# Each expert's weights loaded in two transfers, gate and up columns apart from down columns

## The chip, the cores and the metric

The kernel runs on all 8 cores of one Trainium2 chip. Each core computes 2048 of the 2 x 8192 output positions on its own. The metric is the device time of the slowest core in microseconds (us).

## The reference

A trunk of two layers. Layer 0 adds a short convolution and then a mixture of experts, layer 1 adds sliding-window attention and then a mixture of experts. The expert part is what matters here:

```
logits -> 1 group of 4, then the top 2 of its 8 experts, for every token
for e in range(32):
    hdn = silu(t @ w_gate[e]) * (t @ w_up[e])       # 1024 -> 256
    out = out + (hdn * combine[:, e:e+1]) @ w_down[e]  # 256 -> 1024
```

## The kernel before

The span has four stages: the convolution of layer 0 with its routing (to about 430 us), the experts of layer 0 (to about 803 us), the attention of layer 1 with its routing (to about 1337 us), and the experts of layer 1 with the final norm behind them. The change lies in the two expert stages, `phase_moe`.

Tokens are sorted by expert into slots of a DRAM tensor `xs`, 160 slots for each of 32 experts. A block "m" is one expert with its 160 slots. Tokens past the 160th of an expert go to overflow blocks "o" of 128 slots; there are 33 in layer 0 and 31 in layer 1, the most that any routing could need, and where the routing needs fewer the rest run on nothing: their row numbers lie out of bounds and the indirect loads skip those rows. `seq` lists the blocks: after the first few m and o take turns.

One expert's weights are 128 partitions x 6144 columns of bf16, 1.5 MB: columns 0 to 2047 gate, 2048 to 4095 up, 4096 to 6143 down. They lie in three slots of `arena` in turn (`g % 3`), so the load for expert i+3 may begin when expert i is done. An overflow block's weights are gathered by row number into two buffers in turn, `arena[:, 3]` and `wov`, when the block before the last has used them (`load_wo`).

There are two ways for an expert's weights. In the stages before, POOL's queue copies 16 or 17 experts of the layer from the f32 input `wcat` into the bf16 DRAM tensor `wb` (`COPIED`: 0, 1, 2 and most odd ones); SyncE (SP) issues their loads on its hardware queue (`load_copied`). The others are loaded by POOL (GpSimd) on its software queue straight from `wcat`, with the cast (`load_w`).

The order around the change:

- TensorE, `moe_pe`: for each block k, gate and up products of block k+1 (`GU_pe`, L1008), the transpose of block k+3 (L971), down products of block k (`DN_pe`, L1031). `GU_pe` begins with a wait for the block's whole weights. It raises `up` at its end, `DN_pe` raises `down`.
- SP, `moe_sp`: for each m block k, the row loads of the m block at k+3 (L888, L890), the write of `ym` (L905, after `ymc`), the load of expert i+3 if it is a copied one (after `down` of block k, L589), the write of `yh` (L910).
- POOL, `moe_pool`: for each block, the gather of rows for an o block ahead (`xo`, L159); in an m block with i+3 not copied the load of expert i+3 after `down` (L583), but where an o block follows, that load is put off into the o block (`late`), behind `load_wo`; in an o block `load_wo` (after `down` of that block), the late load, and the scatter of `yo` (L163) after `y67`.

All of POOL's transfers share one software queue and all of SP's one hardware queue; both run on the core's 16 DMA engines.

## Time and profile before

| | |
|---|---|
| time, median of 3 runs | 1776.75 us (1771.78 to 1777.12) |
| the profiled execution | 1793.17 us, span of its slowest core (core 3) 1792.0 us |
| spans of the 8 cores | 1748.6 to 1792.0 us |
| busy share of the span, core 3 | PE 71%, PEld 55%, DVE 47%, ACT 42%, POOL 40% |
| DMA, core 3 | 314.59 MB, mean 176 GB/s |
| DMA queues, core 3 | software q0 178.10 MB, 56.0% of 16 engines; hardware q1 134.33 MB, 21.9% |

PE is TensorE's matmuls, PEld its weight loads. The times in the views count from the span's start. "<-" in a wait names what ended it; `sb_arena<-wcat` is an expert's weights, `sb_wov<-wcat,sb_o_rw` and `sb_arena<-wcat,sb_o_rw` are an overflow block's, `sb_arena<-wb` those of a copied expert. PEclk is the granted clock of TensorE as a share of full speed. GB/s is what was written by the DMA engines, so a load with a cast from f32 reads twice that.

### The profile page before, as it was taken

To read this page: it belongs to the slowest core of one execution; us is meant where nothing else is said; L and a number is where in the kernel's file an instruction comes from. 1 tells how busy PE (TensorE), PEld (TensorE's weight loads), DVE (VectorE), ACT (ScalarE), POOL (GpSimd) and SP (SyncE) were. 2 spreads that over 40 slices of the span, in tenths; PEclk is the share of its full clock that TensorE was granted. 3 is DMA by queue.
4 is the path that set the end of the run, shared out by engine and by line. 5 is a ranking of instruction groups with operands and counts; after the bars stand their busy time and mean duration, and the time that the engine had idled before them with its cause. 6 is when DMAs were issued, how large, how long until landed. Compare 5 with 4: busy or idle time off the path is not lost.

```text
span 1792.0 us, 33939 instructions; the slowest of 8 cores (1748.6 to 1792.0 us)
## 1 busy us (share of the span) xinstructions
PE 1281.2 (71%) x11490; PEld 989.8 (55%) x11490; DVE 850.9 (47%) x1947; ACT 744.9 (42%) x1197; POOL 718.9 (40%) x889
## 2 busy tenths in 40 slices
PE   3998999864667776871567886778736787788553
PEld 2787788753555564651334555555534566666442
DVE  2567567655222222221357778777552222222277
ACT  2454344432333333332367766666412333333253
POOL 2011432234323223223687667654242233232377
PEclk9899899967888888895678888888758899998855
DMA  9998998963999899779878544435446799999695
GB/s 164 236 141 189 166 128 132 176 120 89 199 224 217 207 221 205 183 212 197 159 139 150 119 112 104 85 75 106 123 154 165 206 247 242 245 252 242 188 314 191
DMA packets 99756, 314.59 MB, mean 176 GB/s; under 512 B 35779, under 2 KB 46403, under 8 KB 89172
## 3 DMA queue, kind: packets, MB, share of 16 engines
q0 software_dynamic: 54336, 178.10, 56.0%
q1 hardware_dynamic: 45252, 134.33, 21.9%
q8 instruction: 96, 1.57, 0.4%
q14 instruction: 72, 0.59, 0.1%
HBM read 566.13 MB, written 163.58 MB: 407 GB/s over the span
## 4 chain that ended last, share of the span: by engine, by line
PE 37%; DMA 25%; DVE 14%; issue 10%; POOL 8%; ACT 4%; DVEq 1%; another core or an unknown queue 0%; POOLq 0%; ACTq 0%; SPq 0%
DMA sb_wov<-wcat,sb_o_rw 11%; PE psb L1008 9%; PE psb L679 6%; DMA sb_arena<-wcat 5%; PE psb L1031 5%; DMA sb_arena<-wcat,sb_o_rw 5%; PE psb L386 4%; PE psb L1350 4%; PE psb L691 2%; PE psb L971 2%; DMA sb_arena<-w_in 2%; PE psb L298 2%; PE psb L1401 1%; POOL sb_y L159 1%; DMA sb_y<-ys,sb_slot 1%
## 5 line engine op out<-in xcount | busy, mean ns | idle before, releaser
L1116 DVE TENSOR_TENSOR sb_hd<-psb,sb_sil 128x256 bf16<-128x256 f32 (+1 forms) x128 | 58.6, 458 | 493.1 <-PE psb L1008 443.7
L1008 PE MATMUL psb<-sb_xT,sb_arena 128*128 128x160 bf16 x2048 | 176.7, 252 | 66.8 <-DMA sb_arena<-wcat 63.8
L679 PE MATMUL psb<-sb_xnA,sb_arena 128*128 128x256 bf16 (+1 forms) x1728 | 206.4, 282 | 20.7 <-DVE sb_xnA L778 12.1
L1008 PEld LDWEIGHTS psb<-sb_xT,sb_arena 128*128 128x128 bf16 x2048 | 164.2, 107 | 92.6 <-issue 91.7
L679 PEld LDWEIGHTS psb<-sb_xnA,sb_arena 128*128 128x128 bf16 x1728 | 171.0, 105 | 46.2 <-issue 22.6
L1031 PE MATMUL psb<-sb_arena,sb_hd 128*128 128x512 bf16 (+1 forms) x640 | 163.2, 385 | 0.6 <-ACT sb_yo L1078 0.3
L1074 ACT ACTIVATE sb_yh<-psb 32x1024 f32<-32x1024 f32 x64 | 64.8, 1012 | 169.2 <-PE psb L1031 166.5
L1064 ACT ACTIVATE sb_sil<-psb 128x256 f32<-128x256 f32 (+1 forms) x128 | 52.7, 412 | 181.3 <-PE psb L1008 171.6
L1055 ACT ACTIVATE sb_xT<-psb 128x1024 bf16<-128x1024 bf16 x64 | 65.6, 1024 | 143.7 <-PE psb L971 137.7
L159 POOL DMA_INDIRECT sb_xo<-xs,sb_o_rx x64 | 65.8, 1028 | 142.9 <-PE psb L971 115.8
L1008 PE MATMUL psb<-sb_xU,sb_wov 128*128 128x128 bf16 x1024 | 74.9, 241 | 64.4 <-DMA sb_wov<-wcat,sb_o_rw 64.3
L1008 PEld LDWEIGHTS psb<-sb_xU,sb_wov 128*128 128x128 bf16 x1024 | 70.3, 109 | 76.9 <-issue 74.2
L163 POOL DMA_INDIRECT xs<-sb_xr,sb_slot x66 | 70.3, 1065 | 87.1 <-DVE sb_slot L484 44.5
L159 POOL DMA_INDIRECT sb_wov<-wcat,sb_o_rw x32 | 32.1, 1002 | 163.0 <-PE psb L1031 146.2
L578 POOL DMA_DIRECT2D wb<-wcat x99 | 53.3, 546 | 99.2 <-PE psb L679 99.0
L159 POOL DMA_INDIRECT sb_arena<-wcat,sb_o_rw x32 | 32.1, 1002 | 151.2 <-PE psb L1031 131.6
L1031 PEld LDWEIGHTS psb<-sb_arena,sb_hd 128*128 128x128 bf16 (+1 forms) x640 | 54.1, 99 | 68.6 <-issue 31.8
L163 POOL DMA_INDIRECT ys<-sb_yo,sb_o_rx x64 | 64.7, 1012 | 66.5 <-ACT sb_yo L1078 36.8
L1008 PE MATMUL psb<-sb_xU,sb_arena 128*128 128x128 bf16 x1024 | 68.5, 230 | 32.0 <-DMA sb_arena<-wcat,sb_o_rw 31.8
L159 POOL DMA_INDIRECT sb_y<-ys,sb_slot x66 | 72.1, 1093 | 43.0 <-PE psb L1411 22.3
L1008 PEld LDWEIGHTS psb<-sb_xU,sb_arena 128*128 128x128 bf16 x1024 | 64.9, 104 | 42.3 <-issue 37.5
L1350 PE MATMUL psb<-sb_xq,sb_arena 128*128 128x256 bf16 x512 | 71.7, 301 | 22.8 <-DVE sb_rp L1535 9.7
(209 smaller groups left out, 2920.2 us busy)
## 6 DMA issues: line engine op xcount, KB each, us to landing
wb<-wcat POOLq DMA_DIRECT2D x99, 512.0 KB, 10.6
sb_arena<-wb SPq DMA_DIRECT2D x33, 1536.0 KB
sb_arena<-wcat POOLq DMA_DIRECT2D x31, 1536.0 KB
ys<-sb_ym SPq DMA_DIRECT2D x64, 512.0 KB
sb_xg<-xs SPq DMA_DIRECT2D x64, 256.0 KB
xs<-sb_zrow SPq DMA_DIRECT2D x1, 10240.0 KB, 121.0
sb_h<-xT POOLq DMA_DIRECT2D x8, 1024.0 KB, 34.0
ys<-sb_yh SPq DMA_DIRECT2D x64, 128.0 KB
```

The costliest lines, as they stand in the source:

```text
L159: return nc.gpsimd.indirect_dma_start(out=out, out_offset=None, in_=src, in_offset=bass.IndirectOffsetOnAxis(ap=idx, axis=0), bounds_check ...
L163: return nc.gpsimd.indirect_dma_start(out=dst, out_offset=bass.IndirectOffsetOnAxis(ap=idx, axis=0), in_=src, in_offset=None, bounds_check ...
L386: mm = nc.tensor.matmul(ps[:, 3584 + 64 * b:3584 + 64 * b + 36], lhsT=B["x32"][:, c, 128 * b:128 * b + 128], rhs=B["wr"][:, c, :], start=( ...
L578: nc.gpsimd.dma_start(out=dst, in_=src).then_inc(S("cp%d%d" % (l, i % 4)), 16)
L679: mm = nc.tensor.matmul(ph(bank, half, n), lhsT=wcol(j, c, part), rhs=xn[ti % 2][:, c, :n], start=(c == 0), stop=(c == NCH - 1))
L1008: mm = nc.tensor.matmul(ps[:, bank * 512 + f * n:bank * 512 + (f + 1) * n], lhsT=w_[:, col:col + 128], rhs=x_[:, c, 0:n], start=(c == 0), ...
L1031: mm = nc.tensor.matmul(ps[0:b - a, (bank + half) * 512:(bank + half + 1) * 512], lhsT=hd[G % 2][:, f, a:b], rhs=w_[:, col:col + 512], sta ...
L1055: nc.scalar.activation(out=xT[gm(l, i) % 5][:, :, 0:128], in_=ps[:, (n % 2) * 512:(n % 2) * 512 + 512].bitcast(BF16).rearrange("p (c x) -> ...
L1064: nc.scalar.activation(out=sil[G % 2][:, :, 0:n], in_=ps[:, 1024:1024 + 2 * n].rearrange("p (f x) -> p f x", f=2), func=AF.Silu).then_inc( ...
L1074: nc.scalar.activation(out=yh[g % 2][:], in_=ps[0:T2, 3072:4096], func=AF.Copy).then_inc(S("y67"), 1)
L1116: nc.vector.tensor_tensor(out=hd[G % 2][:, :, 0:n], in0=ps[:, 1536:1536 + 2 * n].rearrange("p (f x) -> p f x", f=2), in1=sil[G % 2][:, :, ...
L1350: mm = nc.tensor.matmul(ph(4, half, n), lhsT=w3[:, c, col + half * 128:col + half * 128 + 128], rhs=x_[:, c, :n], start=(c == 0), stop=(c ...
```

## The change

The weights of an m block are loaded in two transfers: part 0, columns 0 to 4095 (1 MB, gate and up), and part 1, columns 4096 to 6143 (0.5 MB, down). Each has its own semaphore (`w`/`wx` for the software queue, `wc`/`wd` for the hardware queue). Part 0 of expert i+3 is issued after `up` of expert i, part 1 where the whole load was issued before. On POOL, part 0 isn't put off: where an o block follows, it is issued in the m block, ahead of `load_wo`, and only part 1 is late. On SP, part 0 stands ahead of the `ym` write. `GU_pe` waits for part 0 alone, and `DN_pe` waits for part 1. Overflow blocks' gathers stay whole; both `wait_weights` of an o block wait for the same count of the same semaphore, of which the second adds nothing.

```diff
--- before.py
+++ after.py
@@ -127,7 +127,7 @@
         def S(name):
             if name not in made:
                 fresh = name.rstrip("0123456789") in SOFT or not spare
-                if name.startswith("fy"):
+                if name.startswith(("fy", "wx")):
                     made[name] = loaded.pop()
                 else:
                     made[name] = es.enter_context(nc.semaphore(name)) if fresh else spare.pop()
@@ -577,22 +577,24 @@
             dst, src = [w[l][e * 128:(e + 1) * 128, :].rearrange("p f -> (p f)")[a:a + PIECE] for w in (wb_d, wcat_d)]
             nc.gpsimd.dma_start(out=dst, in_=src).then_inc(S("cp%d%d" % (l, i % 4)), 16)
 
-        def load_w(l, e):
-
-            g = gm(l, e)
-            nc.gpsimd.dma_start(out=arena[:, g % 3, :], in_=wcat_d[l][e * 128:(e + 1) * 128, :]).then_inc(S("w%d" % (g % 3)), 16)
-
-        def load_copied(l, e):
-
-            g, i = gm(l, e), COPIED[l].index(e)
+        PART = [slice(0, 4096), slice(4096, 6144)]
+
+        def load_w(l, e, part):
+
+            g, cols = gm(l, e), PART[part]
+            nc.gpsimd.dma_start(out=arena[:, g % 3, cols], in_=wcat_d[l][e * 128:(e + 1) * 128, cols]).then_inc(S(("w%d", "wx%d")[part] % (g % 3)), 16)
+
+        def load_copied(l, e, part):
+
+            g, i, cols = gm(l, e), COPIED[l].index(e), PART[part]
             sp.wait_ge(S("cp%d%d" % (l, i % 4)), 48 * (i // 4 + 1))
-            nc.sync.dma_start(out=arena[:, g % 3, :], in_=wb_d[l][e * 128:(e + 1) * 128, :]).then_inc(S("wc%d" % (g % 3)), 16)
-
-        def weights_at(l, e):
+            nc.sync.dma_start(out=arena[:, g % 3, cols], in_=wb_d[l][e * 128:(e + 1) * 128, cols]).then_inc(S(("wc%d", "wd%d")[part] % (g % 3)), 16)
+
+        def weights_at(l, e, part):
 
             g = gm(l, e)
             mine = [x for x in range(g + 1) if x % 3 == g % 3 and (x % NE in COPIED[x // NE]) == (e in COPIED[l])]
-            return "wc%d" % (g % 3) if e in COPIED[l] else "w%d" % (g % 3), 16 * len(mine)
+            return (("wc%d", "wd%d") if e in COPIED[l] else ("w%d", "wx%d"))[part] % (g % 3), 16 * len(mine)
 
 
         nc.gpsimd.dma_start(out=h[:, :, x_cols(0)], in_=xT3[:, :, x_cols(0)]).then_inc(S("x0"), 16)
@@ -642,7 +644,8 @@
                                       in_=zrow[:].bitcast(U16).unsqueeze(1).to_broadcast([128, 32 * CAP // 128, D])).then_inc(S("zero"), 16)
                     for e in range(3):
                         sp.wait_ge(S("jval"), NS - 8 + 2 * e + 2)
-                        load_copied(0, e)
+                        load_copied(0, e, 0)
+                        load_copied(0, e, 1)
 
                 def conv_pool():
                     for j in range(8):
@@ -872,9 +875,9 @@
                         return arena[:, gm(l, i) % 3, :]
                     return arena[:, 3, :] if go(l, i) % 2 == 0 else wov[:, :]
 
-                def wait_weights(kind, i):
+                def wait_weights(kind, i, part):
                     if kind == "m":
-                        name, n = weights_at(l, i)
+                        name, n = weights_at(l, i, part)
                         pe.wait_ge(S(name), n)
                     else:
                         pe.wait_ge(S("wo%d" % (go(l, i) % 2)), 16 * (go(l, i) // 2 + 1))
@@ -901,11 +904,14 @@
                         kind, i = seq[k]
                         if kind == "m":
                             g = gm(l, i)
+                            if i + 3 < NE and i + 3 in COPIED[l]:
+                                sp.wait_ge(S("up"), G0 + k + 1)
+                                load_copied(l, i + 3, 0)
                             sp.wait_ge(S("ymc"), g + 1)
                             nc.sync.dma_start(out=ys[i * 128:(i + 1) * 128, :], in_=ym[g % 2][:].bitcast(I32)).then_inc(S("ym%d" % (g % 2)), 16)
                             if i + 3 < NE and i + 3 in COPIED[l]:
                                 sp.wait_ge(S("down"), G0 + k + 1)
-                                load_copied(l, i + 3)
+                                load_copied(l, i + 3, 1)
                             sp.wait_ge(S("y67"), G0 + k + 1)
                             nc.sync.dma_start(out=ys[4096 + i * T2:4096 + (i + 1) * T2, :], in_=yh[g % 2][:].bitcast(I32)).then_inc(S("yh%d" % (g % 2)), 16)
 
@@ -941,17 +947,19 @@
                         kind, i = seq[k]
                         if kind == "m":
                             if i + 3 < NE and i + 3 not in COPIED[l]:
+                                pool.wait_ge(S("up"), G0 + k + 1)
+                                load_w(l, i + 3, 0)
                                 if k + 1 < K and seq[k + 1][0] == "o" and seq[k + 1][1] + 2 < J:
                                     late = i + 3
                                 else:
                                     pool.wait_ge(S("down"), G0 + k + 1)
-                                    load_w(l, i + 3)
+                                    load_w(l, i + 3, 1)
                         else:
                             g = go(l, i)
                             if i + 2 < J:
                                 load_wo(i + 2)
                             if late:
-                                load_w(l, late)
+                                load_w(l, late, 1)
                                 late = 0
                             pool.wait_ge(S("y67"), G0 + k + 1)
                             scatter(ys[:], o_rx[l][:, i:i + 1], yo[g % 2][:].bitcast(I32), NSLOT - 1).then_inc(S("yo%d" % (g % 2)), 16)
@@ -994,7 +1002,7 @@
                     G = G0 + k
                     x_, n = x_of(kind, i)
                     w_ = w_of(kind, i)
-                    wait_weights(kind, i)
+                    wait_weights(kind, i, 0)
                     if kind == "m":
                         pe.wait_ge(*free_of(("h", l, i // 4)))
                     pe.wait_ge(*free_of((kind, l, i)))
@@ -1018,6 +1026,7 @@
                     kind, i = seq[k]
                     G = G0 + k
                     w_ = w_of(kind, i)
+                    wait_weights(kind, i, 1)
                     pe.wait_ge(S("hd"), G + 1)
                     parts = [(0, 128, 4), (128, CAP, 6)] if kind == "m" else [(0, 128, 6)]
                     for (a, b, bank) in parts:
@@ -1311,7 +1320,8 @@
                     sp.wait_ge(S("proj"), last_rope(NT - 1) + 1)
                     sp.wait_ge(S("vproj"), NT)
                     for e in range(3):
-                        load_copied(1, e)
+                        load_copied(1, e, 0)
+                        load_copied(1, e, 1)
 
                 def ones_blocks(kb):
```

## Rows read from the trace of the kernel before

**Rows 1.** chain that ended last, on the page, by engine (share of the span).

```profile
PE 37%; DMA 25%; DVE 14%; issue 10%; POOL 8%; ACT 4%; DVEq 1%; another core or an unknown queue 0%; POOLq 0%; ACTq 0%; SPq 0%
```

**Rows 2.** waits of TensorE from 433 to 803 us: total us, times, longest.

```profile
PE psb L1008 <- DMA sb_arena<-wcat: 39.7, 9, 6.8
PE psb L1008 <- DMA sb_wov<-wcat,sb_o_rw: 25.0, 6, 8.0
PE psb L1008 <- DMA sb_arena<-wcat,sb_o_rw: 24.1, 8, 10.9
```

**Rows 3.** the same waits from 1337 to 1690 us.

```profile
PE psb L1008 <- DMA sb_wov<-wcat,sb_o_rw: 39.4, 13, 12.9
PE psb L1008 <- DMA sb_arena<-wcat: 24.1, 12, 3.4
PE psb L1008 <- DMA sb_arena<-wcat,sb_o_rw: 7.7, 1, 7.7
```

**Rows 4.** two steady stretches; last columns PEclk, DMA share, GB/s.

```profile
450.00:800.00 350.00, 261.44 (x2798) 203.88 (x2799) 86.26 (x147) 110.83 (x150) 96.47 (x102) 0.87 0.89 211
1351.00:1657.00 306.00, 237.73 (x2595) 183.50 (x2595) 81.87 (x140) 104.12 (x139) 91.75 (x96) 0.90 0.93 234
```

**Rows 5.** timeline, 1507 to 1533 us: start, us, engine, line.

```profile
1507.86 1.01 POOL L159 DMA_INDIRECT sb_arena<-wcat,sb_o_rw  x1 [7.02 <-PE psb L1031]
...
1508.87 0.60 POOL L583 DMA_DIRECT2D sb_arena<-wcat  x1
...
1512.77 2.39 PE L1008 MATMUL psb<-sb_xT,sb_arena 128*128 128x160 bf16 x32
...
1514.04 0.43 SPq L589 DMA_DIRECT2D sb_arena<-wb  x1
...
1516.76 1.95 PE L1008 MATMUL psb<-sb_xU,sb_arena 128*128 128x128 bf16 x32
...
1517.69 1.00 POOL L159 DMA_INDIRECT sb_wov<-wcat,sb_o_rw  x1 [4.72 <-PE psb L1031]
...
1521.38 1.02 POOL L159 DMA_INDIRECT sb_xo<-xs,sb_o_rx  x1 [1.41 <-PE psb L971]
...
1524.41 3.37 PE L1008 MATMUL psb<-sb_xT,sb_arena 128*128 128x160 bf16 x32 [3.43 <-DMA sb_arena<-wcat]
...
1530.38 1.95 PE L1008 MATMUL psb<-sb_xU,sb_wov 128*128 128x128 bf16 x32 [0.64 <-DMA sb_wov<-wcat,sb_o_rw]
1530.51 0.99 POOL L159 DMA_INDIRECT sb_arena<-wcat,sb_o_rw  x1 [8.11 <-PE psb L1031]
1531.51 0.60 POOL L583 DMA_DIRECT2D sb_arena<-wcat  x1
```

**Rows 6.** windows of two such cycles.

```profile
1516.80:1538.10 21.30, 17.23 (x186) 13.19 (x185) 5.48 (x8) 7.53 (x11) 6.70 (x7) 0.92 0.95 240
1538.10:1559.70 21.60, 17.24 (x192) 13.56 (x191) 5.83 (x11) 7.00 (x11) 6.69 (x7) 0.92 0.97 243
```

**Rows 7.** windows inside one cycle.

```profile
1510.00:1517.00 7.00, 7.00 (x84) 5.21 (x81) 3.44 (x8) 2.45 (x4) 1.80 (x2) 1.00 0.90 126
1517.00:1521.00 4.00, 3.98 (x47) 2.59 (x44) 0.69 (x2) 1.42 (x3) 2.01 (x2) 1.00 1.01 215
1522.00:1530.00 8.00, 5.33 (x44) 4.45 (x44) 1.04 (x2) 1.72 (x4) 0.40 (x1) 0.79 1.01 339
1530.50:1533.00 2.50, 2.50 (x42) 2.30 (x41) 0.43 (x2) 0.80 (x2) 2.22 (x3) 1.00 0.63 166
```

**Rows 8.** DMA queues from 1501 to 1512 us: packets, MB, share of 16 engines.

```profile
q1 hardware_dynamic: 692, 2.88, 76.1%
q0 software_dynamic: 684, 0.16, 20.1%
```

**Rows 9.** DMA issues of the span: KB each, median us to landing.

```profile
sb_arena<-wcat POOLq DMA_DIRECT2D x31, 1536.0 KB
...
sb_arena<-wq POOLq DMA_DIRECT2D x2, 1024.0 KB, 17.9
```


## The prediction

> **What bounds the kernel now.** I read four views in this order. The chain that ended last first: TensorE holds 37% of it and DMA 25% [rows 1], so transfers are the second largest part of the path. Then TensorE's waits in the two expert stages: in layer 0 they wait 39.7 + 25.0 + 24.1 = 88.8 us for weights [rows 2], in layer 1 39.4 + 24.1 + 7.7 = 71.2 us [rows 3], 160 us together. The reader is to see which loads these are: the experts cast by POOL (`sb_arena<-wcat`) and the overflow blocks' gathers, so all of POOL's queue. No wait names `sb_arena<-wb`, the copied experts of SP's queue. Third the windows: over the steady stretches the DMA engines are 0.89 busy in layer 0 and 0.93 in layer 1 [rows 4]. So two limits lie close together, the order in POOL's queue and the DMA engines themselves. The forecast hangs on which remains.
>
> Fourth the timeline of one cycle [rows 5]. It holds two experts (one cast, one copied) and two overflow blocks, and lasts 21.3 to 21.6 us [rows 6]. The cast load is issued at 1508.87 and TensorE gets it at 1524.41, 14.9 us after its issue has ended, with a wait of 3.43 us. The gather for `wov`, issued at 1517.69 behind it in the queue, is got at 1530.38, 11.7 us after its issue, with a wait of 0.64 us. The other gather, issued at 1507.86 ahead of the load, is used from 1516.76 without a wait. The gathers move next to nothing here: q0 wrote 0.16 MB between 1501 and 1512, for 684 packets [rows 8], where one set of weights is 1.5 MB. So `wov` is late because it stands behind a load of 1.5 MB, and because its small packets then alternate with the large ones of q1: the two queues' packet counts in that stretch are 684 and 692 [rows 8].
>
> **Part by part.** A wait's price is more than its length: after the wait of 3.43 us the product L1008 took 3.37 us, without a wait 2.39 [rows 5], because TensorE, idle before, was granted the lower of its two levels (1.2 and 2.4 GHz) for a while: 0.79 on average over 1522 to 1530, 1.00 over 1510 to 1517 [rows 7].
>
> 1. POOL's part 0. It is issued when POOL is through with the row gather of 1521.38, so at 1522.4 and not at 1531.5: 9.1 us earlier. `up` of that expert is up by then (its product ended at 1512.77 + 2.39 = 1515.2). It is needed three experts later, so with 14.9 + 9.1 = 24 us to go where 14.9 us fell 3.4 us short. This wait (24 us in layer 1, most of the 39.7 in layer 0) should go, if the DMA engines have room.
>
> 2. POOL's part 1, 0.5 MB, stays where the load was. The `wov` gather issued 8.2 us behind it (1508.87 + 0.60 to 1517.69) had 1.5 MB in front and now has 0.5 MB. At the pace of the old load, 14.9/3 = 5.0 us, it is through before the gather is issued. The gather then lands in about the 6 us that lay between 1524.4 and 1530.4. It is used 12.7 us after issue now, or 8 to 9 us after with all waits gone, so this wait goes too.
>
> 3. The other gather, issued at 1530.51, now stands behind part 0, where it had nothing in front of it. At the old pace part 0 takes 14.9 x 2/3 = 9.9 us and lands at 1532.4, and with 6 us for the gather itself that is 1538.3. It is used 1516.76 - 1507.86 = 8.9 us after its issue, at 1539.4. This is what is late next, with about 1 us to spare, and the seed of the slower rival.
>
> 4. SP's part 0 goes out after `up` of the cast expert, at 1524.41 + 3.37 = 1527.8 instead of a cycle after 1514.04, so at 1535.4: 7.6 us earlier. It stands in front of the `ym` write of that expert. Nobody waits for it: the `ym` buffer is wanted two experts later, some 21 us. The row loads of SP stand ahead of the added wait, and the `ymc` wait behind it comes later in any case, so the wait holds nothing up.
>
> 5. 64 more issues, 31 of them on POOL [rows 9] at 0.60 us each [rows 5] = 19 us, on an engine busy 96 of 350 us [rows 4]; SP's 33 at 0.43 us likewise. They lie beside other work and cost nothing on the path; without that cover 19 us at most. TensorE has 64 more waits, for data that came long before: no row shows one alone; I take 0, at most 0.1 us each (6 us), and not below 0.
>
> 6. The gain. If nothing but TensorE limited a cycle, it would fall to 21.3 - 3.43 - 0.64 - 0.98 (slow clock) = 16.3 us. But in a cycle the DMA engines are busy 0.95 x 21.3 = 20.2 us and 0.97 x 21.6 = 21.0 us [rows 6], and the bytes stay the same. So DMA is next, a little below the present time. What the earlier issues can win is the room in it: 0.63 busy between 1530.5 and 1533, where POOL's next load has only been issued, and 0.90 between 1510 and 1517 [rows 7]. I take that the share rises to 0.97, the most that a whole cycle shows [rows 6]. Then layer 1 gives 306 x (1 - 0.93/0.97) = 12.6 us and layer 0 gives 350 x (1 - 0.89/0.97) = 28.9 us [rows 4], in all 41.5 us. The bounds: nothing, if 0.93 is what the engines reach in such a mix; and 5 us a cycle, or about (306 + 350)/21.5 x 5 = 150 us, if their busy time shrinks to TensorE's. I take 40 us, nearer to the lower end, as the windows are nearly full. The remaining stages have no such waits, and the three loads ahead of each expert stage are issued one behind the other as before: 0 us.
>
> The Trainium skill ("DMA: Bandwidth & Descriptors", section "Anatomy of one DMA — SWDGE (gpsimd) path") speaks against the change: each transfer has a fixed cost of some 2.0 us beside bytes at 436 GB/s, and its rules for authors want at least 1 MiB in one. Charged in full, 64 x 2.0 = 128 us more would be an estimate from that page of some 1905 us. The page puts most of it down to completion, which another transfer covers, and in rows 7 the queues run at 1.01 share with transfers behind each other; so I give the full charge 2% at most.
>
> **Rivals.** (a) The DMA engines, or the memory behind them, are already the limit, and the room in the windows is only latency. For it: 1.01 in two of four windows [rows 7], 0.97 for a cycle. A share counts the time of packets, and where memory is short the packets themselves get longer, on all eight cores alike. Against: layer 0 has the same work and only 0.89. Time: 1777, and some 5 us either way. 18%.
>
> (b) Mixing shortens the DMA work. With the cast load alone on the queues 126 GB/s were written at share 0.90, with `ym` beside it 215 at 1.01 [rows 7]: the load kept its pace and the write came on top. If the new overlap does this all along, a cycle comes to 18.5 us; (306 + 350)/21.5 x 2.9 = 88 us less, 1689. Against: reading f32 costs double, and it is the same 1.5 MB. 14%.
>
> (c) Slower: part 0 in front of the gather, point 3. It decides from the point where part 0 takes over 8.1 + 8.9 - 6 = 11 us from its issue. For it: a load of 1 MB with a cast in another stage landed after 17.9 us [rows 9]. With that, the gather is 17.9 - 11 = 6.9 us late, which outweighs the 3.43 + 0.64 + 0.98 = 5.05 us that go: +1.9 us a cycle, about 30 cycles, 57 us, so 1834. Against: that load of `wq` shares its queue with others, and part 0 goes out where the queue holds only small transfers. 11%. With the 2% above, 13% on this side.
>
> **How the numbers follow.** The sum is made against the profiled execution: 1793.2 - 40 = 1753; the median of the runs shown lies 16.4 us below it, so the predicted time is 1737. Its chance is 55%, its own range 1705 to 1767 (9 to 72 us less). The range for 8 in 10 reaches down to (b)'s middle and up past (a): 1688 to 1786. A measurement of this kernel can tell 0.3%, 5 us, from no change. Faster: the forecast's 55, (b)'s 14 and 2 of (a) = 71%. Same: 14% from (a). Slower: 13 and 2 of (a) = 15%.
>
> **What would show it.** Right: the waits on `sb_arena<-wcat` fall to under a third of 64 us; part 0 of POOL issued 8 to 9 us ahead of part 1; DMA share of the steady stretches 0.95 or more; cycles of about 20 us; fewer L1008 products at 3 us and more. (a): the waits move to other loads or stay, the stretches remain 350 and 306 us at unchanged GB/s. (b): share below 0.95 with cycles under 19 us and a PE near full. (c): waits for `sb_arena<-wcat,sb_o_rw` in layer 1, where there is one now, and for the gather's counterpart `sb_wov` in layer 0, each longer than the wait removed. The prediction is wrong if the shares rise but the stretches don't get shorter.

## The result, and the profile after

| | before | after |
|---|---|---|
| time, median of 20 runs each | 1776.93 us | 1761.12 us |
| ratio | | 0.9913, 95% interval 0.9893 to 0.9933 |
| profiled execution, span of the slowest core | 1792.0 us | 1757.5 us |
| mean of the 8 cores' spans | 1775.5 us | 1744.7 us |

The change makes the kernel faster by 0.87%, 15.5 us; the forecast was 40 us. The direction was right and 1761 us lies near the slow end of the forecast's own range, but the size was not right, and the step that failed is point 6, the room that was read out of the DMA shares. The medians leave disturbed runs in; the ratio compares undisturbed ones.

The chain that ended last, of after:

```profile
PE 38%; DMA 23%; DVE 15%; issue 11%; POOL 8%; ACT 4%; DVEq 1%; POOLq 0%; ACTq 0%; SPq 0%
```

DMA still holds 23% of the chain where it held 25 [rows 1]. TensorE's waits of after, first 433 to 803 us (total us, times, longest), against [rows 2]:

```profile
PE psb L1016 <- DMA sb_arena<-wcat,sb_o_rw: 44.6, 10, 18.8
PE psb L1016 <- DMA sb_wov<-wcat,sb_o_rw: 37.7, 12, 12.8
```

and 1337 to 1690 us, against [rows 3]:

```profile
PE psb L1016 <- DMA sb_wov<-wcat,sb_o_rw: 32.5, 10, 15.4
PE psb L1016 <- DMA sb_arena<-wcat,sb_o_rw: 32.0, 13, 3.7
```

The reader is to see that the 63.8 us of waits for a cast expert are gone to the last, and that the gathers' waits, 96 us before, are 147 now. Of 64 us that went, 51 came back on other transfers of the same queue. As a mean of the 8 cores, 57 us went and 37 came back. The steady stretches of after (last columns granted clock, DMA share, GB/s), against [rows 4]:

```profile
450.00:800.00 350.00, 255.57 (x2804) 193.72 (x2804) 87.51 (x148) 112.03 (x149) 112.53 (x128) 0.88 0.91 216
1351.00:1657.00 306.00, 248.24 (x2807) 185.58 (x2805) 87.33 (x148) 114.04 (x151) 101.69 (x112) 0.97 0.94 237
```

Share and rate rose by 0.02 and 5 GB/s in layer 0 and by 0.01 and 3 GB/s in layer 1. The granted clock in layer 1 rose from 0.90 to 0.97 on this core; on core 4 it is 0.93 in both kernels (its rows stand further down), so that rise isn't one of the whole kernel. The timeline of after, against [rows 5]:

```profile
1497.07 1.02 POOL L159 DMA_INDIRECT sb_xo<-xs,sb_o_rx  x1 [4.88 <-PE psb L979]
...
1498.10 0.61 POOL L585 DMA_DIRECT2D sb_arena<-wcat  x1
...
1502.40 1.95 PE L1016 MATMUL psb<-sb_xU,sb_wov 128*128 128x128 bf16 x32 [0.16 <-issue]
...
1503.02 1.03 POOL L159 DMA_INDIRECT sb_arena<-wcat,sb_o_rw  x1 [4.31 <-PE psb L1040]
...
1504.04 0.61 POOL L585 DMA_DIRECT2D sb_arena<-wcat  x1
...
1511.03 1.00 POOL L159 DMA_INDIRECT sb_wov<-wcat,sb_o_rw  x1 [3.80 <-PE psb L1040]
...
1512.45 1.95 PE L1016 MATMUL psb<-sb_xU,sb_arena 128*128 128x128 bf16 x32 [2.21 <-DMA sb_arena<-wcat,sb_o_rw]
...
1514.24 0.61 PE L979 MATMUL psb<-sb_identb,sb_xo 128*128 128x128 bf16 x8
...
1515.85 1.02 POOL L159 DMA_INDIRECT sb_xo<-xs,sb_o_rx  x1 [2.44 <-PE psb L979]
...
1516.88 0.61 POOL L585 DMA_DIRECT2D sb_arena<-wcat  x1
...
1522.13 1.95 PE L1016 MATMUL psb<-sb_xU,sb_wov 128*128 128x128 bf16 x32 [1.83 <-DMA sb_wov<-wcat,sb_o_rw]
```

L1016 is the line of the gate and up products that was L1008, and L585 issues POOL's parts. Cycles of two experts and two overflow blocks last 21.3 to 21.6 us before [rows 6]; here the products of `wov` begin at 1480.85 (not shown), 1502.40 and 1522.13, that is 21.6 and 19.7 us apart. Part 0 (1498.10) goes out only 4.9 us ahead of the gather for `arena` (1503.02), part 1 at 1504.04 right behind it. The gather is got at 1512.45, 9.4 us after its issue, with a wait of 2.21 us where there was none in the cycle of [rows 5], and the other one (1511.03) at 1522.13, 11.1 us after its issue.

The issues of after, from the page: 64 transfers have become 128.

```profile
sb_arena<-wb SPq DMA_DIRECT2D x33, 1024.0 KB
...
sb_arena<-wcat POOLq DMA_DIRECT2D x31, 1024.0 KB
sb_arena<-wb SPq DMA_DIRECT2D x33, 512.0 KB
...
sb_arena<-wcat POOLq DMA_DIRECT2D x31, 512.0 KB
```

**Where the time went, by stage.** From the first to the last start of a gate or up product of a layer, worked out from the trace of each core, mean over the 8 cores, in us:

```
                              layer 0   layer 1
before                         361.3     336.3
after                          353.8     318.6
only SP's part 0 early (e2)    360.1     326.8
both parts at old place (e1)   352.7     329.8
only POOL's part 0 early (e3)  354.6     318.4
part 0 next to gather (e4)     350.3     315.7
```

By before and after alone layer 0 gave 7.5 us and layer 1 17.7. But the profiled execution of before was a long one: 1793 us, some 16 above its median. The run e2 below takes the same time as before (ratio 1.0004), and its profile is 9.5 us shorter in layer 1. Measured against e2, layer 0 gave 6 us and layer 1 8, together 14.5, close to the 15.5 us of the timed runs. One profile of each kernel is thus good to some 10 us a stage.

### The profile page after: what moved, and what is told of

Its sections match the earlier page's. It is cut to its first block, busy times and chain, and to the rows that moved or that the text cites. A ratio compares the mean times of both kernels' runs of the same rounds, so it can differ in the third digit from the quotient of the medians.

```text
span 1757.5 us, 34125 instructions; the slowest of 8 cores (1726.7 to 1757.5 us)
## 1 busy us (share of the span) xinstructions
PE 1257.3 (72%) x11490; PEld 964.0 (55%) x11490; DVE 848.1 (48%) x1947; ACT 746.4 (42%) x1197; POOL 738.6 (42%) x920
## 3 DMA queue, kind: packets, MB, share of 16 engines
q0 software_dynamic: 58800, 178.10, 56.0%
q1 hardware_dynamic: 50004, 134.33, 22.4%
## 4 chain that ended last, share of the span: by engine, by line
PE 38%; DMA 23%; DVE 15%; issue 11%; POOL 8%; ACT 4%; DVEq 1%; POOLq 0%; ACTq 0%; SPq 0%
DMA sb_arena<-wcat,sb_o_rw 11%; PE psb L1016 9%; PE psb L682 7%; DMA sb_wov<-wcat,sb_o_rw 6%; PE psb L1040 5%; PE psb L386 4%; PE psb L1360 3%; DMA ys<-sb_yh 3%; PE psb L694 2%; PE psb L979 2%; DMA sb_arena<-w_in 2%; POOL sb_xq L1273 2%; POOL sb_y L159 1%; PE psb L1411 1%; PE psb L298 1%
## 5 line engine op out<-in xcount | busy, mean ns | idle before, releaser
L1016 PEld LDWEIGHTS psb<-sb_xT,sb_arena 128*128 128x128 bf16 x2048 | 144.0, 99 | 25.9 <-issue 25.2
L1016 PE MATMUL psb<-sb_xT,sb_arena 128*128 128x160 bf16 x2048 | 156.1, 236 | 0.7 <-ACT sb_sil L1073 0.7
L1016 PE MATMUL psb<-sb_xU,sb_arena 128*128 128x128 bf16 x1024 | 71.7, 235 | 76.6 <-DMA sb_arena<-wcat,sb_o_rw 76.6
L1016 PE MATMUL psb<-sb_xU,sb_wov 128*128 128x128 bf16 x1024 | 73.3, 238 | 70.5 <-DMA sb_wov<-wcat,sb_o_rw 70.2
L1016 PEld LDWEIGHTS psb<-sb_xU,sb_arena 128*128 128x128 bf16 x1024 | 66.8, 107 | 90.4 <-issue 89.4
L1016 PEld LDWEIGHTS psb<-sb_xU,sb_wov 128*128 128x128 bf16 x1024 | 68.5, 108 | 83.9 <-issue 82.4
L163 POOL DMA_INDIRECT ys<-sb_yo,sb_o_rx x64 | 64.4, 1007 | 53.4 <-ACT sb_yo L1087 37.9
L1134 DVE COPY sb_ym<-psb 128x1024 f32<-128x1024 f32 x64 | 78.1, 1221 | 17.0 <-PE psb L1040 16.5
```

Source lines behind the costliest of these rows:

```text
L163: return nc.gpsimd.indirect_dma_start(out=dst, out_offset=bass.IndirectOffsetOnAxis(ap=idx, axis=0), in_=src, in_offset=None, bounds_check ...
L1016: mm = nc.tensor.matmul(ps[:, bank * 512 + f * n:bank * 512 + (f + 1) * n], lhsT=w_[:, col:col + 128], rhs=x_[:, c, 0:n], start=(c == 0), ...
L1134: nc.vector.tensor_copy(out=ym[g % 2][:], in_=ps[:, 2048:3072]).then_inc(S("ymc"), 1)
```

## The experiments

Theory D: the DMA engines' time is the limit, and the order in the queues only decides which transfer is the late one. Theory O: the order in POOL's queue is the limit. Each ratio is against the kernel before, on the same chip.

**e1, both parts at the old place.** In the changed kernel

```
-    pool.wait_ge(S("up"), G0 + k + 1); load_w(l, i + 3, 0)     # and the same on SP
...
-    load_w(l, late, 1)
+    load_w(l, late, 0); load_w(l, late, 1)
```

> Both parts of every load are issued one behind the other where the whole load was issued before; only the separate waits and the smaller packets are left of the change. Theory O (the gain comes from issuing the gate and up columns earlier, and what limits it is the order in POOL's queue): little is left, the waits on sb_arena<-wcat come back because the gate and up columns, the first two thirds of a load, end a third earlier than the whole load: waits of 3.4 us a cycle shrink, but the gather behind keeps its place, 0 to 10 us under the kernel before. Theory D (the DMA engines are the limit in either kernel): within 5 us of the kernel before. If 64 more transfers cost something by themselves it is slower than before by that; at most 10 us expected.

Measured: 0.9964 (0.9933 to 0.9995). Splitting in place wins some 6 us (1 to 12 by the interval), costs of the 64 more transfers included. `GU_pe` no longer waits for the down columns: the waits on cast experts fall from a mean of 57 us a core (27.6 in layer 0, 29.4 in layer 1) to 8.5. The waits on gathers rise from 92 to 127 at the same time.

**e2, only SP's part 0 early.**

> SP issues its part 0 early as in the changed kernel; POOL issues both its parts at the old place. Theory O: no wait names the copied experts before, so nothing is won, 1770 to 1780 us, like the kernel with both parts at the old place. Theory D: filling the DMA engines earlier is what pays, whichever queue does it, so about half of the changed kernel's 16 us. A third possibility: SP's early part takes engine time from POOL's load just when TensorE waits for it, and it is slower than with both at the old place.

Measured: 1.0004 (0.9976 to 1.0033). Issuing the copied experts' gate and up columns early wins nothing. The intervals of e1 and e2 overlap narrowly, so that it costs a few us, by taking engine time from POOL's load, is likely and not shown.

**e3, only POOL's part 0 early.**

> POOL issues part 0 early as in the changed kernel; SP issues both its parts at the old place. Theory O: the whole gain of the changed kernel or more, 1755 to 1762 us, with the waits on the gathers near the 147 us of the changed kernel. Theory D: half of it.

Measured: 0.9907 (0.9875 to 0.9940), the whole gain of the change. So SP's early part 0 adds nothing, and POOL's is worth some 10 us by e3 against e1, or 16 by the changed kernel against e2; the intervals don't say which. The split itself is worth the rest.

**e4, part 0 next to the gather.** In the o block, right behind `load_wo` and the late part 1, and then not in the m block that follows:

```
+    if k + 1 < K and seq[k + 1][0] == "m" and i + 2 < J:
+        e = seq[k + 1][1] + 3
+        if e < NE and e not in COPIED[l]:
+            pool.wait_ge(S("up"), G0 + k + 2)
+            load_w(l, e, 0)
```

> The changed kernel, but POOL's part 0 is issued directly behind the gather of the overflow block before (by then up of the next expert is raised), ahead of the scatter and of the row gather, some 4 us earlier. Theory O: the following gather then finds the queue drained, its waits fall by up to 2 us a cycle, 10 to 40 us under the changed kernel. Theory D: no change beyond 5 us, since the engines have no room; the waits only move.

Measured: 0.9862 (0.9829 to 0.9896), some 9 us under the changed kernel, and the two intervals just touch. That lies between the theories: D expected 5 us at most, O 10 or more through shorter waits on the gathers. These didn't get shorter: their mean is 129 us a core in e4 and 130 in the changed kernel. The timeline of e4 (L1022 is the gate and up line):

```profile
1505.66 1.95 PE L1022 MATMUL psb<-sb_xU,sb_arena 128*128 128x128 bf16 x32 [0.58 <-DMA sb_arena<-wcat,sb_o_rw]
1505.85 0.99 POOL L159 DMA_INDIRECT sb_wov<-wcat,sb_o_rw  x1 [4.44 <-PE psb L1046]
1506.83 0.61 POOL L585 DMA_DIRECT2D sb_arena<-wcat  x1
...
1514.29 0.99 POOL L159 DMA_INDIRECT sb_arena<-wcat,sb_o_rw  x1 [4.18 <-PE psb L1046]
...
1516.00 3.21 PE L1022 MATMUL psb<-sb_xU,sb_wov 128*128 128x128 bf16 x32 [2.49 <-DMA sb_wov<-wcat,sb_o_rw]
```

Part 0 (1506.83) now follows the gather for `wov` directly and stands 7.5 us ahead of the gather for `arena` (1514.29), where the change left 4.9. In the change POOL first issues the row gather `xo`, which waits for a transpose of TensorE, and with a wait moved in front of the product before it that transpose came later: 1514.24, 1515.85, 1516.88 in the timeline of after. Part 0 was held up behind a wait for a gather.

**f1, the changed kernel without the gathers; f2, the kernel before without them.**

```
-    gather(w_of("o", j), o_rw[l][:, j:j + 1], wcat_d[l][:], NE * 128 - 1).then_inc(S("wo%d" % (g % 2)), 16)
...
-    pe.wait_ge(S("wo%d" % (go(l, i) % 2)), 16 * (go(l, i) // 2 + 1))
+    pe.wait_ge(S("table"), 3 * l + 2 + go(l, i) % 2)
```

> The changed kernel without the 64 gathers of the overflow blocks' weights and without the waits for them (no block has overflow rows to compute with them here); everything else, all other bytes included, stays. Theory O (the gathers' place in POOL's queue is the limit): the 130 us of waits on gathers go with them, cycles fall towards TensorE's 16 to 17 us, 100 us or more under the changed kernel, below 1660. Theory D (the DMA engines are full): since gathers write nearly nothing, the waits move to the experts' weights and the time falls by 10 to 40 us at most, 1720 to 1750, with the DMA share at 0.97 or above.

> The same left out of the kernel before. If splitting the loads matters by itself, whole loads keep their waits (64 us on sb_arena<-wcat) and this is clearly slower than the changed kernel without gathers, by 10 to 30 us. If splitting pays only by what it does to the gathers behind a load, both come out within 5 us of each other.

The first expectation is wrong in one remark: some blocks do have overflow rows. The software queue writes 1.8 MB less as a mean of the cores, so these two leave out about one block's real weights a core besides the empty gathers. Measured: f1 0.9765 (0.9718 to 0.9813), f2 0.9789 (0.9752 to 0.9825). With every gather gone the changed kernel would be 26 us faster, not 100. Its waits from 430 to 790 us on its slowest core:

```profile
PE psb L1039 <- ACT sb_yo L1086: 43.8, 7, 16.3
PE psb L1039 <- ACT sb_sil L1072: 39.9, 7, 11.3
```

L1039 is the line of the down products. These are no waits for part 1, which is new there: each ends right after the ScalarE (ACT) copy that it names, and that copy, or the one ahead of it, had waited for an earlier write of `yo` or `yh` to land, so that its buffer was free. One such case, with the product behind it:

```profile
530.30 1.01 ACT L1082 ACTIVATE sb_yh<-psb 32x1024 f32<-32x1024 f32 x1 [14.01 <-DMA ys<-sb_yh]
531.22 0.41 ACT L1072 ACTIVATE sb_sil<-psb 128x320 f32<-128x320 f32 x1
...
531.84 1.48 PE L1039 MATMUL psb<-sb_arena,sb_hd 128*128 128x512 bf16 x3 [10.16 <-ACT sb_sil L1072]
```

84 us of waits for writes of results stand where 82 us for gathers stood. The same stretch of f2:

```profile
PE psb L1007 <- DMA sb_arena<-wcat: 43.0, 11, 5.4
PE psb L1030 <- ACT sb_yo L1077: 28.0, 6, 8.1
```

Here they are the whole load and the scatter of `yo`. And f1 and f2 lie within each other's intervals: where no gather is behind the loads, splitting them is worth 0.24%, which these runs can't tell from nothing. They can't tell it from the 0.87% of the change either, so that the change pays mostly by what it does between the loads and the gathers is suggested and not shown.

**f3, fewer bytes on SP's queue.** SP doesn't load the down columns of the copied experts from the fourth on, and `DN_pe` doesn't wait for them.

> The changed kernel, but the copied experts from the fourth on don't load their down columns (part 1 of SP's loads, 0.5 MB a cycle of about 5 MB written, is left out; the products use what the slot holds). POOL's queue is untouched. Theory D: DMA work falls by 7 to 10%, and the cycle with it: 1.4 to 2 us a cycle, 40 to 60 us less, 1700 to 1720. Theory O: POOL's queue keeps its order and its own bytes, so 0 to 15 us.

Measured: 0.9812 (0.9770 to 0.9853), 18 us less than the changed kernel, 0.9913. Theory D expected 40 to 60 us under the changed kernel, O at most 15: between the two. Bytes count, but not in full, and the gathers' waits stay, 129 us as a mean of the cores.

**f4, a third buffer for the overflow blocks' weights.** To make room, the row buffers `xo` fall from 5 to 4 and `xU` from 3 to 2.

```
+    wov2 = sb(st, "wov2", [128, 6144], BF16)
-    return arena[:, 3, :] if go(l, i) % 2 == 0 else wov[:, :]
+    return (arena[:, 3, :], wov[:, :], wov2[:, :])[go(l, i) % 3]
...
-    if i + 2 < J: load_wo(i + 2)
+    if i + 3 < J: load_wo(i + 3)
```

> The changed kernel with a third buffer for the overflow blocks' weights, so that each gather is issued one o block (some 10 us) earlier relative to its use; to make room the ring of row buffers xo falls from 5 to 4 and xU from 3 to 2. All bytes stay. Theory O: the waits on gathers go, and the time comes near the kernel without gathers, 60 us or more under the changed kernel. Theory D: the gathers are in time, the waits move to expert weights, 0 to 20 us less.

Measured: 0.9886 (0.9845 to 0.9927), not told apart from the change. TensorE's waits, 1340 to 1640 us:

```profile
PE psb L1041 <- DMA sb_arena<-wcat: 22.8, 12, 3.3
PE psb L1041 <- ACT sb_yo L1088: 22.0, 13, 3.0
PE psb L1017 <- DMA sb_arena<-wcat: 5.4, 5, 1.3
PE psb L1017 <- DMA sb_arena<-wcat,sb_o_rw: 5.3, 1, 5.3
```

The gathers are in time (5.3 us in one wait). On L1041, the down products, 22.8 us are waits for part 1. The 22.0 us put down to `sb_yo` are waits for the scatter of `yo`, again a transfer of POOL's queue:

```profile
1439.98 1.02 ACT L1088 ACTIVATE sb_yo<-psb 128x1024 f32<-128x1024 f32 x1 [6.01 <-DMA ys<-sb_yo,sb_o_rx]
...
1441.14 1.87 PE L1041 MATMUL psb<-sb_arena,sb_hd 128*32 128x512 bf16 x4 [2.04 <-ACT sb_yo L1088]
```

No wait for a row buffer is among those of this stretch. The gathers were put right and the same time was lost on other transfers. This refutes theory O in the form that the gathers' place is the limit: the order decides which transfer is late, and is likely worth some us (e4), but not the rest.

**g1, fewer bytes on POOL's queue.** POOL loads no down columns at all (31 transfers left out).

> The changed kernel, but the cast experts don't load their down columns (part 1 of POOL's loads, 31 transfers of 0.5 MB written and 1 MB read, is left out). Theory D (the DMA engines' time is the limit): these packets take about twice the engine time for each KB that the copied ones take, so leaving them out is worth about twice what it was to leave out SP's (1755 us): 1720 to 1740. Theory O (order in POOL's queue): the gather behind part 1 finds an empty queue too, and the other gather, behind part 0, stays late: 10 to 20 us.

Measured: 0.9493 (0.9459 to 0.9527), 1693 us, more than either theory expected.

**g2, f4 and f3 together.**

> Three buffers for the overflow blocks' weights and the copied experts' down columns left out, both as in the runs before. Theory D with order as a second limit: either alone gave 4 or 18 us under the changed kernel; with the order out of the way fewer bytes pay in full, 27 transfers of 0.5 MB at some 240 GB/s = 59 us, so about 1705 to 1720. If a third limit (TensorE with its clock, or waits between engines) stands just behind, it stays at 1740 or above.

Measured: 0.9648 (0.9617 to 0.9679), 1723 us, just above the 1705 to 1720 expected. In f3 only 18 us came of leaving out the same bytes; here 0.9886 - 0.9648 = 2.4%, 42 us, are won. An estimate of it can be worked out from the page of f4:

```profile
q0 software_dynamic: 58800, 180.84, 58.7%
q1 hardware_dynamic: 50004, 134.33, 22.7%
```

22.7% of 1758.6 us are 399 us of all 16 engines for 134.33 MB, 2.97 us for each MB. The 27 transfers of 0.524 MB that g2 leaves out are 14.2 MB, 42 us. For POOL's queue the page of after gives

```profile
q0 software_dynamic: 58800, 178.10, 56.0%
q1 hardware_dynamic: 50004, 134.33, 22.4%
```

56.0% of 1757.5 us for 178.10 MB, 5.53 us for each MB; 31 transfers are 16.2 MB, 90 us, and g1 won 4.2%, 75 us. (The 5.53 is a mean over that queue's transfers, most but not all of them with a cast.) What the queues themselves gave back stands on the pages of g1 and g2:

```profile
q0 software_dynamic: 54336, 161.83, 54.3%
q1 hardware_dynamic: 46116, 120.17, 21.2%
```

54.3% of 1690.4 us are 918 us where the changed kernel has 984, so 66 us less for 16.3 MB, 4.1 us for each MB. 21.2% of 1722.7 us are 365 us where f4 has 399, 34 us less for 14.2 MB, 2.4 us for each MB. The means on the page are thus too high for the transfers left out, and that the 42 us came out to the microsecond is luck.

g2 is the cleaner test. Next to nothing waited for SP's loads in f4 (0.5 us as a mean of the cores) or for SP's write of `yh` (4 us), and POOL's queue has the same transfers in the same order, so nearly all of the 42 us come from transfers of the other queue that took time of the same 16 engines. That is theory D. g1 is not so clean: with the bytes it also takes away the issue and the wait for part 1, and what stood in front of the next gather. No run leaves these out and keeps the bytes.

**g3, e4 and f4 together.**

> Part 0 next to the gather of the o block before (1754 us) together with three buffers for the overflow blocks' weights. All bytes stay. Theory D: no more than 5 us from part 0 next to the gather alone, 1750 to 1760, with the DMA share at 0.97 to 1.0. Theory O: the two gains add, 1740 or less.

Measured: 0.9893 (0.9866 to 0.9919), no better than f4 and if anything slower than e4 alone. The gathers are nearly in time, but the down products now wait for the scatter of `yo`, ahead of which part 0 was put. TensorE's largest waits, 1340 to 1640 us:

```profile
PE psb L1047 <- ACT sb_yo L1094: 41.7, 18, 4.3
PE psb L1047 <- ACT sb_yh L1090: 8.3, 4, 3.1
```

There are only two `yo` buffers, and no run has a third.

**What all these kernels wait for.** TensorE's waits in front of the gate, up and down products of both layers, summed from the trace of each core, mean over the 8 cores, in us. "Cast loads" counts both parts. "Writes" are the waits put down to ScalarE's copies; on two cores each of f4 and g3 nearly all of these copies had waited for a write of `yo` or `yh`. "All" has up to 5 us more for what is named in no column.

```
                              cast loads   gathers   writes   all
before                            57          92        0     150
only SP's part 0 early (e2)       23         119        0     143
both parts at old place (e1)       8         127        0     137
only POOL's part 0 early (e3)      0         135        3     139
after                              0         130        3     133
part 0 next to gather (e4)         0         129        2     132
three gather buffers (f4)         38          34       52     129
both (g3)                          6          16      112     139
SP's down columns out (f3)         0         129        0     130
three buffers, the same out (g2)  46          35       21     107
POOL's down columns out (g1)       0          80        0      82
```

Six of the orders with all their bytes, e1 to f4 and g3, wait 129 to 139 us, whichever transfer they put last. Only g1 and g2, with fewer bytes, come well below; f3, with fewer bytes on SP's queue and the gathers where they were, doesn't.

**h1 and h2, part 0 put off where cast experts follow each other.** By block, mean of the cores, the changed kernel loses 6 to 9 us against the one before at each of three places of layer 0 (experts 3 and 4; 13 and 14; 23 and 24) and gains elsewhere.

```
-    load_w(l, i + 3, 0)
+    if not (l == 0 and i + 3 in (4, 13, 14, 23, 24)): load_w(l, i + 3, 0)
...
+    if l == 0 and late in (4, 13, 14, 23, 24): load_w(l, late, 0)
     load_w(l, late, 1)
```

> The changed kernel, but for experts 4, 13, 14, 23 and 24 of layer 0 POOL's part 0 is put off behind the gather, like part 1. If part 0 ahead of the gather causes the three losses (7.3, 8.7 and 5.6 us by block), they go and 10 to 20 us are won against the changed kernel: 1742 to 1752 where it takes 1761, all in layer 0. If the losses come from the DMA engines' load where cast experts follow each other, they stay, within 5 us of the changed kernel.

> The same with part 0 next to the gather of the o block before at all other places (1754 us without the put-off). If the losses are the queue's order, both gains add: 1736 to 1746. If they are the engines' load, 1750 to 1757.

Measured: h1 0.9939 (0.9908 to 0.9969), h2 0.9853 (0.9816 to 0.9890), neither better than the kernel it was made from (0.9913 and 0.9862). The losses at the three places shrink: counted from the stage's first product, at block 25 (behind the loads for experts 13 and 14) the changed kernel is 10.9 us behind the one before and h1 1.1. Four blocks later they are 1.3 and 5.1 us behind. So part 0 ahead of the gather caused the dips, and the dips were no lasting loss. The fastest version here is e4 or h2, some 9 to 11 us under the changed kernel; e4's interval just touches that of the change, h2's ends just below it.

## Why the prediction missed

**Point 1, POOL's part 0: right, with a wrong time.** The waits on cast experts fell from 64 us to 0. Part 0 goes out 5.9 us ahead of part 1 (1498.10 and 1504.04) and 4.9 ahead of the gather, not 8 to 9. The 8.1 us between 1522.4 and 1530.51 held the wait of 3.43 us and the slow product of 3.37 us that were to go; point 3 counted them in all the same.

**Point 2, the `wov` gather: wrong.** It was to land in time with only 0.5 MB ahead of it. TensorE waits 70.2 us for the gathers for `wov` in after, and 64.4 before. The term that was mis-sized is the 6 us for the gather itself: the one issued at 1511.03, 7 us behind part 1, was got 11.1 us after its issue. By how much the engines were held up by SP's loads in that time no run shows.

**Point 3, the gather behind part 0: the mechanism was right, the 1 us to spare was not.** It was got 9.4 us after its issue with a wait of 2.21, where point 3 had 7.8 us to landing and 1 to spare. Layer 1 has waits for `sb_arena<-wcat,sb_o_rw` of 32.0 us where it had 7.7 [rows 3]. Rival (c) happened in part: new waits, smaller than those that went. Its price of 1.9 us a cycle didn't come.

**Points 4 and 5: right as far as the runs can tell.** SP's part moved nothing (e2), and with all 64 more transfers e1 is not slower than before. The Trainium skill ("DMA: Bandwidth & Descriptors", section "Anatomy of one DMA — SWDGE (gpsimd) path") charges about 2 us for each transfer, most of it until completion is confirmed. Charged in full that would be an estimate of 128 us from the page's figure. e1 has all 64 more and is 0.36% faster than before, and the waits that its split shortened held only 57 us a core, so the full charge isn't on the path where transfers queue behind each other. A cost of a few us hidden behind e1's gain isn't ruled out.

**Point 6, the gain: this is the step that failed.** I took 1 - 0.89/0.97 of 350 us and 1 - 0.93/0.97 of 306 us, 41.5 us, and forecast 40. The change won 15.5, though the shares did rise, to 0.91 and 0.94 on the slowest core and to 0.95 and 0.99 as means of the cores in the two windows below. Two things were wrong with it.

First, the rows were those of the slowest core in one long execution. It took 16.4 us more than the median; the same bytes in more time give a lower share, and the step took the whole of that room off and then the 16.4 us besides. Between the two profiled executions the time fell by 34 us (1793.2 to 1759.3), between the medians by 16: by this working 16 of the 24.5 us between forecast and measurement are a double count. The share of 0.89 wasn't the kernel's either. From 450 to 760 us the cores of that execution stand at 0.87 to 0.96, mean 0.92. Core 4 has

```profile
450.00:760.00 310.00, 240.43 (x2619) 189.01 (x2648) 81.29 (x140) 104.28 (x140) 97.08 (x102) 0.90 0.96 225
```

before and, after,

```profile
450.00:760.00 310.00, 244.28 (x2650) 187.53 (x2648) 82.28 (x141) 104.41 (x140) 106.38 (x117) 0.88 0.95 223
```

Its layer 0 took 357.8 us before and 358.0 after. The formula, 1 - 0.96/0.97, leaves it 1% of room.

Second, a share isn't room, and 0.97 was no ceiling. From 1351 to 1610 us core 4 has, in turn, before, after, with three buffers (f4), and with both (g3):

```profile
1351.00:1610.00 259.00, 205.45 (x2255) 158.45 (x2280) 70.76 (x120) 89.87 (x121) 80.38 (x85) 0.93 0.97 240
```

```profile
1351.00:1610.00 259.00, 221.11 (x2421) 166.94 (x2419) 77.65 (x132) 96.01 (x128) 89.50 (x98) 0.93 1.00 244
```

```profile
1351.00:1610.00 259.00, 216.29 (x2377) 162.65 (x2375) 73.09 (x126) 94.12 (x127) 93.87 (x102) 0.92 1.01 241
```

```profile
1351.00:1610.00 259.00, 214.44 (x2375) 163.90 (x2373) 71.35 (x125) 93.01 (x125) 93.60 (x102) 0.93 1.02 245
```

The share goes from 0.97 to 1.02 and the rate from 240 to 245 GB/s; as a mean of the cores the share in this window goes from 0.93 before to 0.99 after. g3 has the highest share and is no faster than the changed kernel. Its page shows why a share says so little:

```profile
q0 software_dynamic: 58800, 178.10, 60.1%
```

60.1% of 1769.8 us are 1064 us of the engines, where the changed kernel has 984 for the same bytes and the same number of packets. Rival (a) named this, "the packets themselves get longer", and got 18%. For g3 it was right on the mechanism. The changed kernel itself doesn't show it over the whole span (984 + 394 us on its two queues, before 1004 + 392), and that nothing is left was wrong. Nor does this engine time order the kernels that move all their bytes: as a mean of the cores it is 1386 us for e2, which is no faster than before, and 1439 for h2, the fastest. Of the fewer bytes, core 4 of g1 shows the other side:

```profile
1351.00:1610.00 259.00, 215.54 (x2415) 163.35 (x2416) 82.79 (x134) 100.96 (x133) 96.59 (x100) 0.92 0.93 245
```

At 0.93 share it writes 245 GB/s, what g3 needs 1.02 for, because a third of each cast load is gone, and these take more engine time for each MB than the others.

Whether the packets get longer in the core's own engines or in the memory that the eight cores share was not tried: it needs a run in which only some cores work. It stays open.

Rival (b), that overlap shortens the DMA work, fell: core 4 stays at 240 to 245 GB/s in the four kernels above, the cores of the changed kernel lie between 240 and 251 in that window, and the two cycles timed above took 21.6 and 19.7 us, not 18.5.

**Of the signs that were named**: waits for cast experts under a third, yes; part 0 issued 8 to 9 us ahead of part 1, 5.9; DMA share 0.95 or more, 0.94 and 0.91 on the slowest core; cycles of about 20 us, 21.6 and 19.7.

## What to carry to other kernels

When DMA shares of 0.9 and more stand beside waits for transfers, estimate first what the bytes take: engine time for each MB of each queue, from the page, times the MB of the stage. It is an estimate and no bound, since the engine time of the same bytes differed by 8% between the changed kernel and g3. Where it is near the stage's time, removing a wait moves it to the next transfer, be it a gather, a second part or the write of a result; here waits of 150 us, mean of the cores, were 133 afterwards, and the time moved by 15. Read the share on all cores, and in an execution near the median, before it goes into a sum. Look what the issuing engine waits for ahead of the moved issue. And before a wait is put down to a transfer that the row doesn't name, see when the instruction it does name ended, and what that one had waited for.

## What the runs showed of the hardware

To leave out 16.3 MB of loads with a cast from f32 took 66 us off the time of all 16 engines and 75 us off the kernel (g1); 14.2 MB of loads without one took 34 us off the engines and 42 off the kernel (g2 against f4). Transfers of one queue thus slow those of the other: the 42 us came from a queue whose loads next to nothing waited for. The engine time of the same 178.10 MB on the software queue was 984 us in the changed kernel and 1064 in g3. And one profile can be 16 us above its kernel's median: by e2, which takes as long as before, layer 1 of the profiled execution of before was 9.5 us long.
